# Memory projection and first FFN on operands without the norm's factor, which is multiplied in at eviction

**Profile.** How to read it: one execution, slowest core, us unless ns; L and a number is a source line. 1 busy time by engine, 2 the same in 40 slices (tenths; PEclk the granted TensorE clock), 3 DMA queues, 4 the chain that set the end, 5 groups by cost and what they waited for, 6 DMA issues and landing times.

```text
span 1779.3 us, 29142 instructions
## 1 busy us (share of the span) xinstructions
PE 1684.4 (95%) x10774; PEld 1505.4 (85%) x10774; DVE 1226.6 (69%) x2011; ACT 946.6 (53%) x1634; POOL 14.2 (1%) x20
## 2 busy tenths in 40 slices
PE   6999999899999999997899999879999989889997
PEld 5888897698888888886788889868999888689996
DVE  6666656667777777765677766757777666477775
ACT  5555553555554555556655554445665443356653
POOL 1000000000000000000000000000000000000000
PEclk9999999999999999999999999989999999999999
DMA  7454563245546554551255456304554643135442
GB/s 278 166 187 147 193 219 113 89 164 197 189 149 211 190 189 156 199 176 37 81 210 189 159 179 234 111 13 169 187 189 142 213 174 117 48 142 190 174 150 102
DMA packets 47792, 285.60 MB, mean 161 GB/s; under 512 B 6044, under 2 KB 6940, under 8 KB 24528
## 3 DMA queue, kind: packets, MB, share of 16 engines
q1 hardware_dynamic: 45072, 278.94, 44.5%
q10 hardware_dynamic: 2240, 4.67, 0.7%
q0 software_dynamic: 384, 0.68, 0.1%
HBM read 283.22 MB, written 1.05 MB: 160 GB/s over the span
## 4 chain that ended last, share of the span: by engine, by line
PE 85%; DVE 8%; ACT 4%; issue 2%; DMA 0%; ACTq 0%; DVEq 0%
PE ps_gemm L150 32%; PE ps_gemm L158 15%; PE ps_gemm L161 15%; PE ps_gemm L160 8%; PE ps_gemm L159 8%; DVE s_wlo L90 3%; ACT s_whi L81 1%; PE ps_gemm L893 1%; PE ps_s L893 1%; PE ps_gemm L918 1%; ACT s_work L941 1%; PE ps_sum L200 1%; PE ps_sum L918 0%; ACT s_work L930 0%; PE ps_gemm L890 0%
## 5 line engine op out<-in xcount | busy, mean ns | idle before, releaser
L90 DVE TENSOR_TENSOR s_wlo<-s_wraw,s_whi 128x1024 fp32r<-128x1024 f32 (+3 forms) x604 | 625.5, 1077 | 409.9 <-ACT s_whi L81 409.8
L81 ACT ACTIVATE s_whi<-s_wraw 128x1024 fp32r<-128x1024 f32 (+3 forms) x602 | 534.1, 935 | 415.2 <-PE ps_gemm L161 206.6
L150 PE MATMUL ps_gemm<-s_xr,s_whi 128*128 128x256 f32 x2192 | 401.2, 286 | 8.2 <-DVE s_xr L379 4.4
L150 PEld LDWEIGHTS ps_gemm<-s_xr,s_whi 128*128 128x128 f32 x2192 | 343.6, 193 | 14.3 <-issue 9.7
L150 PE MATMUL ps_gemm<-s_xr,s_wlo 128*128 128x256 f32 x1096 | 310.7, 283 | 0.0
L158 PE MATMUL ps_gemm<-s_xr,s_whi 128*128 128x512 f32 x704 | 279.2, 398 | 4.9 <-DVE s_mem_v L796 3.1
L161 PE MATMUL ps_gemm<-s_xr,s_whi 128*128 128x512 f32 x704 | 278.6, 397 | 0.0
L150 PEld LDWEIGHTS ps_gemm<-s_xr,s_wlo 128*128 128x128 f32 x1096 | 210.9, 192 | 0.0
L158 PE MATMUL ps_gemm<-hid_r,s_whi 128*128 128x512 f32 x528 | 208.6, 395 | 0.0
L161 PE MATMUL ps_gemm<-hid_r,s_whi 128*128 128x512 f32 x528 | 208.2, 394 | 0.0
L160 PE MATMUL ps_gemm<-s_xr,s_wlo 128*128 128x256 f32 x704 | 197.2, 280 | 0.0
(11 more groups left out here) (371 smaller groups left out, 2193.8 us busy)
## 6 DMA issues: line engine op xcount, KB each, us to landing
s_wraw<-in_stream_dram SPq DMA_DIRECT2D x178, 1024.0 KB, 4.8
s_wraw<-in_stream_dram SPq DMA_DIRECT2D x96, 704.0 KB, 4.0
s_wraw<-in_stream_dram SPq DMA_DIRECT2D x16, 768.0 KB, 4.2
s_wraw<-in_stream_dram SPq DMA_DIRECT2D x14, 512.0 KB, 3.3
s_room<-in_o_bias_dram ACTq DMA_DIRECT2D x1, 1536.0 KB, 10.2
s_room<-in_mem_dram SPq DMA_DIRECT2D x4, 256.0 KB, 4.4
s_x<-in_x_dram SPq DMA_DIRECT2D x1, 1024.0 KB, 5.6
s_room<-in_e_alibi_dram ACTq DMA_DIRECT2D x1, 1024.0 KB, 6.0
```

Of the source, the lines that this page charges most:

```text
L81: c.act.activation(c.whi[:, slot, s], c.wraw[:, raw, s], ACT.Copy).then_inc(c.hi_ready, 1)
L90: last = c.dve.tensor_tensor(c.wlo[:, slot, s], c.wraw[:, raw, s], c.whi[:, slot, s].bitcast(F32), ALU.subtract)
L150: last = pe.matmul(out, a, b, start=start and i == 0, stop=stop and i == 2, skip_group_check=skip)
```

**Starting point.**

| what | value |
|---|---|
| median of 3 runs | 1784.3 us (1783.83 to 1784.7) |
| the profiled execution | 1781.1 us, span 1779.3 us |
| TensorE busy (PE) | 1684.4 us, 95% |
| DVE busy | 1226.6 us, 69% |
| ScalarE busy (ACT) | 946.6 us, 53% |
| mean granted TensorE clock | 0.986 |
| chain that ended last, by engine | PE 85%, DVE 8%, ACT 4%, issue 2% |

**Computes.**

```python
# x: (1, 256, 1024), mem: (1, 256, 1024), float32
def rms_norm(x, g):
    return x * rsqrt(mean(x * x, axis=-1) + 1e-6) * g

def swiglu(x, w_in, w_out):            # w_in: 1024 x 5632, w_out: 2816 x 1024
    gate, up = split(x @ w_in, 2, axis=-1)
    return (silu(gate) * up) @ w_out

mem_kv = rms_norm(mem, mem_norm_g) @ mem_w_kv      # 1024 x 1024: 512 columns of keys, 512 of values
for i in range(2):
    x = x + 0.5 * swiglu(rms_norm(x, ffn1_norm_g[i]), ffn1_w_in[i], ffn1_w_out[i])
    x = x + mixer(rms_norm(x, mix_norm_g[i]), mem_kv) @ w_out
    x = x + 0.5 * swiglu(rms_norm(x, ffn2_norm_g[i]), ffn2_w_in[i], ffn2_w_out[i])
# then a second block: two mixers, each followed by an FFN with a short convolution
```

**Patch.** The operand of the memory projection is now mem times the norm's gains, without the factor, split straight away into the buffer that later holds the FFN's activations (`y_hi`, `y_lo`); x times its gains is split in the same way into the usual operand buffer (`xhi`, `xlo`). The factor of mem is applied where keys (`take`) and values (a multiplication by a column, `inv_col`) leave PSUM, and "ffn1_0" joins the late stages, whose gate and up products are multiplied by the factor behind PSUM. The squares are taken after the splits. Unit 0 of the weights is loaded ahead of mem, and unit 1 ahead of x, which no longer waits for mem.

```diff
-LATE_SCALED = ("mix_a", "ffn2_0", "ffn1_1", "mix_b", "ffn2_1", "mix_e", "mix_o")
+LATE_SCALED = ("ffn1_0", "mix_a", "ffn2_0", "ffn1_1", "mix_b", "ffn2_1", "mix_e", "mix_o")
...
 def memory_pe(c, cnt):
+    feature_tiles_pe(c, cnt, 0, 2, KD, c.y_hi, c.y_lo, (c.xlo_ready, 1))
+    cnt.xn += KD
+    feature_tiles_pe(c, cnt, 1, 2, KD, c.y_hi, c.y_lo)
     norm_sum_pe(c, cnt)
-    feature_tiles_pe(c, cnt, 0, 2, KD, c.xhi, c.xlo, (c.xlo_ready, 1))
...
+    banks = [next_bank(c, cnt), next_bank(c, cnt)]
+    token_unit_pe(c, 2, banks, 4 * P, KD, KD // 2, 0, c.y_hi, c.y_lo)
+    c.pe.wait_ge(c.const_in, c.constants)
+    inverse_columns_pe(c, cnt)
+    token_unit_pe(c, 3, banks, 4 * P, KD, KD // 2, 1, c.y_hi, c.y_lo)
+
+def early_hi_act(c, cnt, dst, src, gain):
+    for k in range(KD):
+        if src is c.mem and k % 2 == 0:
+            c.act.wait_ge(c.mem_in[k // 2], 16)
+        c.act.activation(dst[:, k, :], src[:, k, :], ACT.Identity, scale=c.gains[:, gain + k:gain + k + 1]).then_inc(c.xhi_ready, 1)
     cnt.xn += KD
...
+def early_lo_dve(c, cnt, dst, src, hi, gain):
+    for k in range(KD):
+        c.dve.wait_ge(c.xhi_ready, cnt.xn + k + 1)
+        c.dve.scalar_tensor_tensor(dst[:, k, :], src[:, k, :], c.gains[:, gain + k:gain + k + 1],
+                                   hi[:, k, :].bitcast(F32), ALU.mult, ALU.subtract).then_inc(c.xlo_ready, 1)
...
+def memory_act(c, cnt, gain, x_gain):
     split_below(split_hi, c, cnt, 1)
-    inverse_act(c, cnt)
-    rounded_act(c, cnt)
+    early_hi_act(c, cnt, c.y_hi, c.mem, gain)
+    split_below(split_hi, c, cnt, 2)
+    all_squares_act(c, cnt, c.mem)
     split_below(split_hi, c, cnt, 3)
     c.act.wait_ge(c.x_in, 16)
-    all_squares_act(c, cnt, c.x)
+    early_hi_act(c, cnt, c.xhi, c.x, x_gain)
     split_below(split_hi, c, cnt, 4)
     inverse_act(c, cnt)
-    split_below(split_hi, c, cnt, 5)
-    c.act.wait_ge(c.unit_done, 4)
-    rounded_act(c, cnt)
+    all_squares_act(c, cnt, c.x)
     split_below(split_hi, c, cnt, 6)
...
 def memory_dve(c, cnt, gain, x_gain):
+    split_below(split_lo, c, cnt, 1)
+    early_lo_dve(c, cnt, c.y_lo, c.mem, c.y_hi, gain)
+    split_below(split_lo, c, cnt, 2)
     all_squares_dve(c, cnt)
-    split_below(split_lo, c, cnt, 1)
+    split_below(split_lo, c, cnt, 3)
+    early_lo_dve(c, cnt, c.xlo, c.x, c.xhi, x_gain)
+    split_below(split_lo, c, cnt, 4)
     inverse_dve(c, cnt)
-    normed_dve(c, cnt, c.mem, gain)
-    split_below(split_lo, c, cnt, 3)
-    c.dve.wait_ge(c.x_in, 16)
+    for i in range(2):
+        take(c, cnt, i, pair(c.mem_k, i), slice(0, 2 * T))
     all_squares_dve(c, cnt)
-    for i in range(2):
-        copy_out(c, cnt, i, pair(c.mem_k, i))
+    inverse_columns_dve(c, cnt)
     split_below(split_lo, c, cnt, 5)
-    inverse_dve(c, cnt)
-    normed_dve(c, cnt, c.x, x_gain)
+    c.dve.wait_ge(c.unit_done, 4)
     for mt in range(2):
-        copy_out(c, cnt, 3, c.mem_v[:, mt, :])
+        c.dve.tensor_scalar(c.mem_v[:, mt, :], bank_of(c, cnt.out), c.inv_col[:, mt:mt + 1], None, ALU.mult).then_inc(c.bank_free, 1)
+        cnt.out += 1
...
+            load_unit(c, 0, None)
             for k in range(0, KD, 2):
                 sp.dma_start(c.mem[:, k:k + 2, :], h["mem"][:, k:k + 2, :]).then_inc(c.mem_in[k // 2], 16)
-            load_unit(c, 0, None)
-            sp.wait_ge(c.mem_in[KD // 2 - 1], 16)
+            load_unit(c, 1, None)
             sp.dma_start(c.x, h["x"]).then_inc(c.x_in, 16)
-            for u in range(1, len(dict(STAGE_UNITS)["mem"])):
+            for u in range(2, len(dict(STAGE_UNITS)["mem"])):
```

More of the change, by code:

```diff
@@ L167, in block, with first_products_pe @@
     return c.whi[:, u % SPLIT, s], c.wlo[:, u % SPLIT, s]
-def first_products_pe(c, cnt, banks, u, ready, late, groups=None):
+def first_products_pe(c, cnt, banks, u, ready, late, groups=None, operands=None):
+    x_hi, x_lo = operands or (c.xhi, c.xlo)
     for k in range(KD):
@@ L181, in first_products_pe @@
                 last = mm3(c.pe, banks[0][:, half * T:(half + 1) * T], *w,
-                           c.xhi[:, k, :], c.xlo[:, k, :], k == 0 and half == 0, k == KD - 1, skip=True)
+                           x_hi[:, k, :], x_lo[:, k, :], k == 0 and half == 0, k == KD - 1, skip=True)
         for g, (first, n) in enumerate(groups or ()):
@@ L481, in ffn_act @@
     late = name in LATE_SCALED
-    if late:
-        inverse_act(c, cnt)
-    elif name != "ffn1_0":
-        inverse_act(c, cnt)
+    inverse_act(c, cnt)
+    if not late:
         rounded_act(c, cnt)
@@ L565, in ffn_dve @@
     late = name in LATE_SCALED
-    if not late and name != "ffn1_0":
+    if not late:
         inverse_dve(c, cnt)
@@ L735, in feature_tiles_pe @@
             if t == 0:
-                last = first_products_pe(c, cnt, [bank], u, ready, late, groups)
+                last = first_products_pe(c, cnt, [bank], u, ready, late, groups, (x_hi, x_lo))
             continue
@@ L1205, in memory_pe @@
 def memory_pe(c, cnt):
+    feature_tiles_pe(c, cnt, 0, 2, KD, c.y_hi, c.y_lo, (c.xlo_ready, 1))
+    cnt.xn += KD
+    feature_tiles_pe(c, cnt, 1, 2, KD, c.y_hi, c.y_lo)
     norm_sum_pe(c, cnt)
-    feature_tiles_pe(c, cnt, 0, 2, KD, c.xhi, c.xlo, (c.xlo_ready, 1))
-    cnt.xn += KD
[L1209 to L1224, removed]
+    banks = [next_bank(c, cnt), next_bank(c, cnt)]
+    token_unit_pe(c, 2, banks, 4 * P, KD, KD // 2, 0, c.y_hi, c.y_lo)
+    c.pe.wait_ge(c.const_in, c.constants)
@@ new lines, in memory_pe @@
+    inverse_columns_pe(c, cnt)
[5 more added lines that the diff above has]
+        c.act.activation(dst[:, k, :], src[:, k, :], ACT.Identity, scale=c.gains[:, gain + k:gain + k + 1]).then_inc(c.xhi_ready, 1)
+    cnt.xn += KD
+    cnt.unscaled += KD
+def early_lo_dve(c, cnt, dst, src, hi, gain):
[3 more added lines that the diff above has]
+                                   hi[:, k, :].bitcast(F32), ALU.mult, ALU.subtract).then_inc(c.xlo_ready, 1)
+    cnt.xn += KD
+    cnt.unscaled += KD
@@ L1235, in memory_act @@
-    rounded_act(c, cnt)
+    all_squares_act(c, cnt, c.x)
     split_below(split_hi, c, cnt, 6)
     cnt.out += 4
+    cnt.columns += 1
 def memory_dve(c, cnt, gain, x_gain):
+    split_below(split_lo, c, cnt, 1)
+    early_lo_dve(c, cnt, c.y_lo, c.mem, c.y_hi, gain)
+    split_below(split_lo, c, cnt, 2)
     all_squares_dve(c, cnt)
-    split_below(split_lo, c, cnt, 1)
+    split_below(split_lo, c, cnt, 3)
+    early_lo_dve(c, cnt, c.xlo, c.x, c.xhi, x_gain)
+    split_below(split_lo, c, cnt, 4)
@@ L2763, in _ @@
                 if name == "mem":
-                    memory_act(c, cnt)
+                    memory_act(c, cnt, gain["mem"], gain["ffn1_0"])
                     act.wait_ge(c.const_in, c.constants)
```

**Effect.** About level: a run takes 0.42% less time than it did.

| | median of 6 runs | lowest to highest | profiled span |
|---|---|---|---|
| before | 1784.5 us | 1783.5 to 1785.8 | 1779.3 us |
| after | 1777.76 us | 1774.29 to 1778.83 | 1775.9 us |

The ratio is 0.9958, with a 95% interval of 0.9945 to 0.997: the change is worth 6.7 us. The forecast was 1768.0 us, a gain of 16.4.

What follows compares the result with a forecast made beforehand. TensorE was taken to wait for operands where the change acts and to set the pace behind that; 4.9 us at the start and 11.5 us ahead of the FFN, together 16.4, gave 1768.0 us, range 1764.0 to 1773.0.

Steps and rivals of the forecast that it cites:

- The direction and the mechanism: Norm taken off both TensorE starts, memory stage and first FFN; faster by over 0.2%, chance 0.95.
- the stretch from memory stage to FFN: Last memory product to end of first FFN unit: 18.7 us become 1.2 + 5.6 + 0.4, 7.2, so 11.5 us less.
- the 1.2 us wait for weights: Ahead of the FFN, TensorE waits only for its first weights' split, estimated 1.2 us, too short for a clock fall.
- the start: Memory stage: constants at about 6.5 us, then splits, first product at about 10.3 instead of 15.17, 4.9 us sooner.
- an earlier start was taken as an earlier end: Memory products keep order and stay continuous, so TensorE's order carries the start's 4.9 us to the end.
- the added multiply: 512-wide DVE multiply in each of 22 FFN units, some 0.68 us, fits beside the 2.36 us split in 5.57 us.
- The memory products were continuous: Memory stage: products keep their order and remain continuous, as units 1 to 3 find their splits ready.

**Why the prediction was wrong.**

The direction and the mechanism were right: TensorE no longer waits between memory stage and FFN, its clock holds there, and it carries the gain through the FFN's weight units. The size was wrong, 16.4 us forecast and 7.05 in the trace at the third FFN unit (6.7 in the medians), because of two terms.

**The main cause of the measured gain** is that x's operand no longer hangs on x's norm. In the kernel before, x's squares, sum and inverse were done at 35.82 us, but its rounding waited for the last memory product (40.34 us), its normalisation and low part went on tile by tile on DVE until 46.21 us, and the next weight split and the copies of the memory values stood behind them on DVE until 50.28 us. TensorE waited 1.04 and 3.07 us, was paced for 0.41 us, and then ran the second FFN unit at the lower clock for 3.05 us more than its 5.57. With the operand taken unscaled during the memory products, the first two FFN units (a unit is a megabyte of weights) take 11.86 instead of 18.71 us behind the last memory product: 6.85 of the 7.05 us. With products of constants put into the 3.07 us wait of the kernel before, the second unit took 5.92 instead of 8.62 us: the lower clock followed from the wait. With the FFN's part of the change alone on the kernel before (x's operand made early without the factor, the memory operand in the other buffer), the same stretch took 12.65 us, and the kernel 1779.98 instead of 1783.36 us. With x normed first, but the buffers separate and the memory stage as after, a wait of 2.48 us and the lower clock came back ahead of the second FFN unit (1780.62 against 1782.66 us). So in this order of work it is the factor at eviction together with the separate buffer, not the buffer alone; the factor at eviction without the buffer was not run. The change also copies the memory values ahead of the next weight split. That order was not run alone either: between the last memory product and 50.28 us DVE was idle for 0.45, 0.15 and 0.52 us only, so by estimate it shortens the wait by at most 1.1 us, and whether the clock would still have fallen is open.

**Wrong: the stretch from memory stage to FFN, forecast 11.5 us.** The step read the 18.7 us from the last memory product to a weight split released at 59.05 us as idle time and one FFN unit. It held two: the first had run from 41.38 to 47.36. One unit of 5.57 us was counted as something to save. With two units the forecast's own terms (1.2 + 0.4 + 11.1) give 6.0 us; 6.85 was measured, as the 1.2 us wait for weights didn't arise, and 0.57 us was lost again in the third unit, which took 6.14 us. There TensorE waited 0.32 us for a bank: the inverse root, a table load of 1.28 us and the next high split follow each other on ScalarE (from 45.15 us), and the low split on DVE behind them, before the eviction at 50.83 that frees the bank.

**Wrong: the start, forecast 4.9 us.** The step took the constants (gains, mean matrix, eps) to land at about 6.5 us, as before. With the first megabyte of weights loaded ahead of mem, and the second and x no longer waiting for mem, they landed at 9.46, and TensorE, ScalarE and DVE wait for them; the first product came at 13.55 instead of 10.3. Which of these loads held them up was not run apart. With only the constants moved to the front it came at 11.21 and the kernel took 1772.61 us, against 1783.36 for the kernel before, run beside it (some 1.6 of this is a clock that happened to hold near 300 us). The Trainium skill, DMA: Bandwidth & Descriptors, section "Issuing engines are not separate DMA queues", says that loads started by different engines run on the same 16 DMA engines and interleave; the trace agrees, with 7.8 us for 512 bytes beside the large loads and 2.1 us ahead of them.

**Wrong in the same term: an earlier start was taken as an earlier end.** The products began 1.62 us sooner but ended 0.77 sooner. 256-wide products showed 0.41 us until 18.59 us in the kernel after and 0.28 from then on; before, it changed near 18.8. The granted clock reads 1.00 in both stretches, but 0.41 us is what such a product takes where it reads 0.50 (50.4 to 56.1 us of the kernel before). So, by the durations, 5.0 us of the work, not 3.6, ran at 1.2 GHz, which costs an estimated 0.72 us, and the two transposes that turn the factor into a column take 0.21. The Trainium skill, TensorE: Matmul & The Clock Gate, section "What's actually happening", says that the half rate is the default and activity releases it; the durations agree, since in both kernels the first products after a long idle stretch took as long as at the lower level.

**Right:** the added multiply stays off the path. It takes 0.69 us, and FFN units follow each other every 5.57 us as before; the distance of 7.05 us holds from the third to the last unit. The memory products were continuous.

The two terms close: 16.4 forecast, less 5.57 for the unit counted as idle, less 4.13 at the start (4.9 forecast, 0.77 measured), plus 1.2 for the wait that didn't arise, less 0.57 in the third unit and a remainder of about 0.3 in the first two, is 7.0.

**What to carry to other kernels.**

A release in the trace names an instruction, not the work that it stands for: before a stretch is called idle, list what the bottleneck engine ran in it, unit by unit. When the largest load is moved to the front of a start, look where the smallest constants land, as everything may wait for them. A norm whose factor is applied at eviction takes the norm's steps out of the chain that feeds the next product (here it was x's normalisation, as its sum and inverse were already done), and where the clock fell in the wait that this removes, the time lost to the clock comes back as well: here 3.05 us.

**What the runs showed of the hardware.**

In the memory stage and the first FFN units, idle stretches of TensorE between products of 2.48, 2.49 and 3.07 us, in three kernels, each came with a fall to the lower clock level; stretches of 0.32 to 1.06 us came with none. The length alone does not decide it: in the last mixer the same stretch of 2.58 us came with a fall in the kernel after (at 1482.8 us, 1.2 us into the products behind it) and with none in the kernel before (at 1488.0 us). With products of constants put into the 3.07 us stretch the clock stayed at 1.00 and the kernel was 2.6 us faster by its medians. A table load followed directly by a split took 1.28 us, and the split began 0.02 us after it (46.09 + 1.28 = 47.37; 47.39).
